# A two-layer decoder trunk: the first expert gather is split by token tile around the router, and ScalarE copies the residual into PSUM

## What was changed

In each layer, the router's logits of tile 1 go to another bank (ps[6]), the ranks of tile 0 are made as soon as tile 0 is routed, and its half of the first job's gather is issued in two parts, one ahead of the second half of tile 1's router product and one behind it; tile 1's half follows by itself when its own ranks are there. The four products with the identity that put the residual into PSUM are gone; ScalarE copies it there in four pieces of 128x512, among its other work, and the wait of the first down product counts them. ScalarE normalizes the rows of tile 1 after a small Exp (its table is loaded ahead), and a small Silu stands ahead of the expert loop. Within the first quart each job also issues tile 0's gather of a following job, whether there is one or not, in place of two `keep_clock` calls, and VectorE computes the gates after the first loop over jobs instead of ahead of it.

```diff
@@ -185,16 +185,15 @@
         ss1 = st[:, 72:76].rearrange("p (t k) -> p t k", t=T)
         ms1 = st[:, 76:80].rearrange("p (t k) -> p t k", t=T)
         rs1 = st[:, 80:84].rearrange("p (t k) -> p t k", t=T)
-        spare = st[:, 104:105]
+        spare = st[:, 110:118]
         ssf = st[:, 106:110].rearrange("p (t n) -> p t n", t=T)
         cmax, rnd = st[0:1, 88:96], st[0:1, 96:104]
         gs_ = st[:, 118:120]
         ex2, den, w1, w2 = st[:, 126:128], st[:, 128:130], st[:, 130:132], st[:, 132:134]
 
-        rt = scr[:, 1024:1024 + 6 * T * NE]
-        lg, lge, routed, second = (rt[:, T * NE * k:T * NE * (k + 1)].rearrange("p (t e) -> p t e", t=T)
-                                   for k in range(4))
-        best = rt[:, 4 * T * NE:6 * T * NE].rearrange("p (t k e) -> p t k e", t=T, k=2)
+        rt = scr[:, 1024:1024 + 3 * T * NE]
+        lg, lge, routed = (rt[:, T * NE * k:T * NE * (k + 1)].rearrange("p (t e) -> p t e", t=T) for k in range(3))
+        best = scr[:, 1536:1536 + 2 * T * NE].rearrange("p (t k e) -> p t k e", t=T, k=2)
         lgp = sb("lgp", [P, T, 8])[:, :, :]
         top = sb("top", [P, 2, T, 8])[:, :, :, :]
         where = sb("where", [P, 2, T, 8], U32)[:, :, :, :]
@@ -424,7 +423,7 @@
                         sp.dma_start(dn_room[1][1][n], down_dram[l, first + 1, :, 1, 512 * n:512 * n + 512]
                                      ).then_inc(landed, 16)
                     if q == 1:
-                        sp.wait_ge(residual_done, l + 1)
+                        sp.wait_ge(residual_done, 2 * T * (l + 1))
                     sp.dma_start(xs[:, :, :].rearrange("p c n -> p (c n)"),
                                  down_dram[l, first].rearrange("p c n -> p (c n)")).then_inc(landed, 16)
                     return
@@ -654,7 +653,8 @@
                     else:
                         pe.wait_ge(xr[n][t], h + 1)
                     for j in range(4):
-                        i = tr(ps[2 * t + h][:, P * j:P * j + P], v[:, 4 * h + j, :], ident[:, :])
+                        i = mm(ps[2 * t + h][:, P * j:P * j + P], v[:, 4 * h + j, :], ident[:, :], is_transpose=True,
+                               start=(j == 0 or n in (0, 2)), stop=True, skip_group_check=True)
                     i.then_inc(xT_ready, 1)
 
             def project0():
@@ -873,11 +873,6 @@
                     m = out_product(l, 1, 1, c)
                 m.then_inc(wo_ready, 1)
 
-            def residual(t, n):
-
-                return mm(ps[2 * t + n][:, :], ident[:, :], xs[:, t, 512 * n:512 * n + 512], start=True, stop=False,
-                          skip_group_check=True)
-
             def router_product(l, t, chunks):
                 if t == 0:
                     pe.wait_ge(wr_ready, l + 1)
@@ -886,7 +881,7 @@
                         pe.wait_ge(hT_ready, 6 * l + 4 + t + 1)
                     if c == C // 2 * (1 - t):
                         pe.wait_ge(xT_act[l], t + 1)
-                    m = mm(ps[4 + t][:, 0:NG + NE], hT[:, c, P * t:P * t + P], wr[:, c, :],
+                    m = mm(ps[(4, 6)[t]][:, 0:NG + NE], hT[:, c, P * t:P * t + P], wr[:, c, :],
                            start=(c == 0), stop=(c == C - 1))
                 if C - 1 in chunks:
                     m.then_inc(lg_ready[l], 1)
@@ -963,34 +958,48 @@
 
             def route(l):
                 router_product(l, 1, range(C // 2))
+                pe.wait_ge(routed_ready[l], 1)
+                mm(ps[6][:, 2 * NE:3 * NE], tri, routed[:, 0, :], start=False, stop=True, skip_group_check=True
+                   ).then_inc(ranks_ready[l], 1)
                 transpose_x(2 * l + 1, 1, (1,))
-                residual(0, 0)
+                pe.wait_ge(pick_ready[l], 1)
+                pe.wait_ge(hp_ready[l], 1)
+                gather_tile(l, 0, range(C // 2))
                 router_product(l, 1, range(C // 2, C))
-                residual(0, 1)
-                residual(1, 0)
-                residual(1, 1).then_inc(residual_done, 1)
-
-                pe.wait_ge(routed_ready[l], 1)
-                mm(ps[6][:, 0:NE], tri, routed[:, 0, :], start=True, stop=True)
-                mm(ps[6][:, NE:2 * NE], ones, routed[:, 0, :], start=True, stop=False)
+                gather_tile(l, 0, range(C // 2, C))
+                keep_clock(1, 7)
                 pe.wait_ge(routed_ready[l], 2)
-                mm(ps[6][:, NE:2 * NE], tri, routed[:, 1, :], start=False, stop=True
-                   ).then_inc(ranks_ready[l], 1)
+                mm(ps[6][:, 2 * NE:3 * NE], ones, routed[:, 0, :], start=True, stop=False)
+                mm(ps[6][:, 2 * NE:3 * NE], tri, routed[:, 1, :], start=False, stop=True).then_inc(ranks_ready[l], 1)
                 mm(ps[7][:, 0:NE], ones, routed[:, 0, :], start=True, stop=False)
-                mm(ps[7][:, 0:NE], ones, routed[:, 1, :], start=False, stop=True
-                   ).then_inc(counts_ready[l], 1)
+                mm(ps[7][:, 0:NE], ones, routed[:, 1, :], start=False, stop=True).then_inc(counts_ready[l], 1)
+
+            def gather_tile(l, t, chunks=range(C)):
+
+                for c in chunks:
+                    m = mm(ps[4 + c // 4][:, P * (c % 4):P * (c % 4) + P], hp[:, t, P * c:P * c + P],
+                           pick[:, t].rearrange("p e s -> p (e s)"), start=(t == 0 and c % 4 == 0), stop=(t == 1),
+                           skip_group_check=True)
+                    if t == 1 and c % 4 == 3:
+                        m.then_inc(xg_ready[l][c // 4], 1)
 
             FIRST, LAST = 0, QUARTS - 1
 
-            def gather_gate_up(l, q, half, gen, job):
-
-                pe.wait_ge(pick_ready[l], job + q + 1)
+            def gather(l):
                 for c in range(C):
                     for t in range(T):
                         m = mm(ps[4 + c // 4][:, P * (c % 4):P * (c % 4) + P], hp[:, t, P * c:P * c + P],
                                pick[:, t].rearrange("p e s -> p (e s)"), start=(t == 0), stop=(t == 1))
                     if c % 4 == 3:
                         m.then_inc(xg_ready[l][c // 4], 1)
+
+            def gather_gate_up(l, q, half, gen, job):
+
+                pe.wait_ge(pick_ready[l], job + q + 2)
+                if q is FIRST:
+                    gather_tile(l, 1)
+                else:
+                    gather(l)
 
                 if half == 0 and q is not FIRST:
                     pe.wait_ge(gu_early, 4 * 16 * (l + 1))
@@ -1009,12 +1018,18 @@
                     if c == C // 2 - 1:
                         m.then_inc(gu_half[l], 1)
                 m.then_inc(a_done[l], 1)
-                keep_clock(1, 5)
+                if q is FIRST:
+
+                    pe.wait_ge(pick_ready[l], job + 3)
+                    gather_tile(l, 0)
+                else:
+                    keep_clock(1, 5)
                 pe.wait_ge(hid_ready[l], job + 1)
                 for c in range(FC):
                     m = tr(ps[7][:, P * c:P * c + P], hid[:, c, :], ident[:, :])
                 m.then_inc(hidT_ready[l], 1)
-                keep_clock(1, 5)
+                if q is not FIRST:
+                    keep_clock(1, 5)
 
             def dn_at(at):
                 return [[[w_dn[:, at, e, c, 512 * n:512 * n + 512] for n in range(2)] for c in range(FC)]
@@ -1100,6 +1115,7 @@
                     gather_gate_up(l, FIRST, 0, gen, job)
                     pe.wait_ge(bounds_ready[l], 1)
                     pe.reg_load(end, bounds[0:1, l, 1:2])
+                pe.wait_ge(residual_done, 2 * T * (l + 1))
                 with pe.Fori(0, end) as job:
                     down_combine(l, FIRST, job)
 
@@ -1141,28 +1157,51 @@
         def _(act):
             A = nc.scalar.activation
 
+            def squares(n, t):
+                if n == 0:
+                    act.wait_ge(x_loaded[t], 16)
+                else:
+                    act.wait_ge(xr[n][t], 2)
+                A(junk[n][t], xs[:, t, :], ACT.Square, accum_out=ss[:, t:t + 1]).then_inc(ss_ready, 1)
+
+            def root(n, t):
+                act.wait_ge(rec_ready, 2 * n + t + 1)
+                A(rstd[:, t:t + 1], ms[:, t:t + 1], ACT.Sqrt).then_inc(rstd_ready, 1)
+
             def square_sums(n):
                 for t in range(T):
-                    if n in (1, 3) and t == 1:
-                        act.wait_ge(xT_ready, 4 * n + 3)
-                        nc.scalar.copy(hT[:, 0:4, P:2 * P], ps[2][:, :].rearrange("p (c s) -> p c s", c=4)
-                                       ).then_inc(xT_act[n // 2], 1)
-                    if n == 0:
-                        act.wait_ge(x_loaded[t], 16)
-                    else:
-                        act.wait_ge(xr[n][t], 2)
-                    A(junk[n][t], xs[:, t, :], ACT.Square, accum_out=ss[:, t:t + 1]).then_inc(ss_ready, 1)
-                    if n in (1, 3) and t == 0:
-                        act.wait_ge(xT_ready, 4 * n + 2)
-                        nc.scalar.copy(hT[:, 4:8, 0:P], ps[1][:, :].rearrange("p (c s) -> p c s", c=4)
```

(90 more changed lines are left out.)

## The computation

```python
def hier_moe(h, w_group, b_group, w_expert, b_expert, w_gate, w_up, w_down):
    t = h.reshape(-1, D)
    gp = softmax(t @ w_group + b_group)
    grp = argmax(gp); pg = gp[grp]                      # one group of 4 for each token
    el = (t @ w_expert + b_expert).reshape(N, 4, 8)[grp]
    pv, pi = top_k(softmax(el), 2)                      # two experts of its 8
    w = pg * pv / sum(pv)
    out = sum over experts e of gates[:, e] * ((silu(t @ w_gate[e]) * (t @ w_up[e])) @ w_down[e])

def reference(x, ...):
    for layer in range(2):
        x = x + mixer(rms_norm(x, attn_norm[layer]))
        x = x + hier_moe(rms_norm(x, ffn_norm[layer]), ...)
    return rms_norm(x, final_norm)
```

## Baseline

| what | value |
|---|---|
| time, median of 3 runs | 678.78 us (678.68 to 679.35) |
| profiled execution, its own time | 678.27 us |
| its span | 676.5 us |
| PE busy | 606.6 us, 90% |
| DVE busy | 220.7 us, 33% |
| ACT busy | 172.9 us, 26% |
| DMA | 230.42 MB, mean 341 GB/s |
| chain that ended last | PE 64%, DMA 28%, DVE 3%, ACT 2% |

### One profiled run, no edit

How to read it: one execution, slowest core, us unless ns; L and a number is a source line. 1 busy time by engine, 2 the same in 40 slices (tenths; PEclk the granted TensorE clock), 3 DMA queues, 4 the chain that set the end, 5 groups by cost and what they waited for, 6 DMA issues and landing times.

```text
span 676.5 us, 9442 instructions
## 1 busy us (share of the span) xinstructions
PE 606.6 (90%) x3436; PEld 293.5 (43%) x3436; DVE 220.7 (33%) x734; ACT 172.9 (26%) x452; POOL 14.1 (2%) x27
## 2 busy tenths in 40 slices
PE   6999999999994959599899999999999687599895
PEld 3444565464441414153426766464244143144431
DVE  1787667143120112112123774151221110111222
ACT  2101366253010111011124875162111110011113
POOL 3010000000000000000000200000000000000000
PEclk9999999999997979699999999999999797989998
DMA  9916796638999999999999992661989999999993
GB/s 331 370 8 265 284 420 251 271 135 323 411 421 419 422 421 420 421 422 420 414 348 308 416 386 108 266 246 51 398 344 423 415 421 422 421 421 419 421 401 137
DMA packets 66683, 230.42 MB, mean 341 GB/s; under 512 B 24912, under 2 KB 24912, under 8 KB 45520
## 3 DMA queue, kind: packets, MB, share of 16 engines
q1 hardware_dynamic: 65824, 229.73, 86.0%
q10 hardware_dynamic: 816, 0.11, 0.1%
HBM read 228.78 MB, written 1.05 MB: 340 GB/s over the span
## 4 chain that ended last, share of the span: by engine, by line
PE 64%; DMA 28%; DVE 3%; ACT 2%; SPq 2%; issue 1%; ACTq 0%; DVEq 0%
DMA weights<-in_moe_w_down 21%; PE ps L1026 11%; PE ps L1004 8%; PE ps L818 8%; PE ps L729 7%; DMA xs<-in_moe_w_down 6%; PE ps L990 4%; PE ps L1032 4%; PE ps L672 3%; PE ps L737 2%; PE ps L768 2%; PE ps L909 2%; PE ps L767 1%; PE ps L783 1%; PE ps L657 1%
## 5 line engine op out<-in xcount | busy, mean ns | idle before, releaser
L1004 PE MATMUL ps<-weights,scr 128*32 128x512 f32 x1088 | 120.2, 594 | 3.9 <-DMA weights<-in_moe_w_up 3.9
L1026 PE MATMUL ps<-weights,scr 128*32 128x512 f32 x480 | 76.4, 679 | 45.3 <-DMA weights<-in_moe_w_down 29.4
L1004 PEld LDWEIGHTS ps<-weights,scr 128*32 128x32 f32 x1088 | 33.8, 110 | 77.2 <-issue 75.4
L990 PEld LDWEIGHTS ps<-scr,vh 128*128 128x128 f32 x544 | 63.1, 192 | 9.4 <-issue 6.1
L1032 PE MATMUL ps<-scr 128*128 128x512 f32 x136 | 63.4, 607 | 2.7 <-DVE scr L1761 1.6
L990 PE MATMUL ps<-scr,vh 128*128 128x128 f32 x544 | 63.9, 276 | 1.4 <-DVE scr L1724 0.8
L818 PE MATMUL ps<-weights,room 128*128 128x512 f32 x128 | 59.3, 594 | 0.0
L1026 PEld LDWEIGHTS ps<-weights,scr 128*32 128x32 f32 x480 | 15.8, 118 | 84.4 <-issue 77.2
L1743 DVE TENSOR_TENSOR scr<-scr,ps 128x256 f32<-128x256 f32 x17 | 10.2, 602 | 108.7 <-ACT scr L1306 108.7
L1303 ACT ACTIVATE scr<-ps,gcol 128x128 f32<-128x128 f32 x68 | 19.4, 368 | 94.6 <-PE ps L990 94.6
L1032 PEld LDWEIGHTS ps<-scr 128*128 128x128 f32 x136 | 24.3, 189 | 41.0 <-issue 36.0
(11 more groups left out here) (244 smaller groups left out, 711.8 us busy)
## 6 DMA issues: line engine op xcount, KB each, us to landing
weights<-in_moe_w_gate SPq DMA_DIRECT2D x60, 1024.0 KB, 14.0
weights<-in_moe_w_up SPq DMA_DIRECT2D x60, 1024.0 KB, 16.0
weights<-in_moe_w_down SPq DMA_DIRECT2D x48, 1024.0 KB, 18.2
weights<-in_ev_w_in SPq DMA_DIRECT2D x5, 2048.0 KB, 17.7
weights<-in_moe_w_down SPq DMA_DIRECT2D x16, 512.0 KB, 15.7
weights<-in_ev_w_out SPq DMA_DIRECT2D x2, 2048.0 KB, 11.6
xs<-in_moe_w_down SPq DMA_DIRECT2D x4, 1024.0 KB, 14.2
weights<-in_moe_w_gate SPq DMA_DIRECT2D x8, 512.0 KB, 12.4
```

What stands on the lines that cost most here:

```text
L990: m = mm(ps[4 + c // 4][:, P * (c % 4):P * (c % 4) + P], hp[:, t, P * c:P * c + P], pick[:, t].rearrange("p e s -> p (e s)"), start=(t == ...
L1004: m = mm(ps[6][SLOTS * e:SLOTS * e + SLOTS, :], xgT[:, c, SLOTS * e:SLOTS * e + SLOTS], w_gu[:, GU_AT[half][e // 2], e % 2, :, c, :], star ...
L1026: m = mm(ps[4 + n][SLOTS * e:SLOTS * e + SLOTS, :], hidT[:, c, SLOTS * e:SLOTS * e + SLOTS], dn[e][c][n], start=(c == 0), stop=(c == FC - 1))
```

## Forecast, written ahead of the run

The expert stage was taken as bound by its one weight stream, which stalls for the first quart's gate and up products. Gains 0.9 + 0.9 + 1.3 - 0.4 = 2.7 us gave 676.1 us, range 674.5 to 678.4.

## Measured

New time over old: 0.9966, so close to no change.

The changed kernel takes 676.97 us (median of 20 runs) beside 679.13 us (20 runs) of the kernel before: ratio 0.9966, 95% interval 0.9958 to 0.9974, so 1.8 to 2.9 us less. The forecast was 676.1 us. Three executions far above the rest, all in the timing of the last experiment (1566 us, and 792 and 791 us of the kernel before), are slow ones and stand in none of its figures.

What follows compares the result with a forecast made beforehand.

Steps and rivals of the forecast that it cites:

- the time follows the start of the first quart's products: Expert stage, both layers: the weight stream waits for first-quart gate and up products to free buffers, so their start counts.
- an earlier gate product in layer 0 is so much time won: Layer 0, first quart: products start near 155.5 us, 0.9 us earlier, and the sum counts 0.9 us for it.
- surplus gather: Layer 1, behind the first quart's last job: delays the first down products by about 0.6 us; 0.4 in the sum.
- ScalarE would take over as what the first gate products wait for: Ahead of the gate products: TensorE ready near 154.1 us, ScalarE's added work ends at 154.3, then xgT scalings take 1.1.
- Two jobs in layer 1: Layer 1, between first-quart jobs: 0.86 us of unused products go, half the 3.57 us gather moves under VectorE's wait; 1.3 us gained.
- The way to slower that was named: ScalarE ahead of xgT: longer queue, Identity behind Exp loads another 1.28 us table per layer; with surplus gather 680.3 us; chance 0.08.

Runs made afterwards that it cites:

- the last experiment: Kernel before, with only a small Exp and its 1.28 us table load put ahead of scaling tile 1's rows: 679.60 us, ratio 1.0004.

## Review

### Why the prediction came out right, and which steps of it missed

The measured outcome: 2.2 us less, 676.97 instead of 679.13 us (1.8 to 2.9 by the interval). **Its main cause is layer 1, whose first quart has two jobs: there the first down products start 2.1 us earlier behind the layer's transposes (38.65 instead of 40.8), and the weight loads behind them keep that lead** (one of the queue's later down loads goes out 71.6 us in instead of 73.8). With the gather whole again in layer 1 alone, those down products started 43.6 us in and the kernel took 681.6 us: 4.9 us later, 4.6 us more. At that rate layer 1's 2.1 us are worth 2.0 of the 2.2. To layer 0 this leaves 0.2 us, and with layer 1 taken at 2.0 the interval of the time allows anything from -0.2 to 0.9.

**That the time follows the start of the first quart's products: right in layer 1, half the story in layer 0.** In layer 1 TensorE's products set the time from the router to the second quart, as the stream stands still between the jobs. In layer 0 the gate products started 1.6 us earlier, and the stream had moved 15.7 MB after 50 us instead of 15.8 (16.1 in a further run with the same code in layer 0, which would be 0.7 us ahead). The forecast counted only the loads that wait for these products. It left out the down loads of the second quart, which wait for the normalized rows of tile 1, since one of them overwrites what the rows are made from. A table load of 1.28 us was put ahead of those rows, and the loads went out at 151.41 us instead of 150.06. There the stream ran dry: its busy share in the microsecond from 151.71 is 0.24, in the same place before 0.92. With the table load behind the rows, and nothing else changed, the share there was 0.80, the stream moved 16.45 MB in 50 us and the median was 676.15 us. So the step of the forecast that missed is that an earlier gate product in layer 0 is so much time won: 0.9 us was forecast for it, about 0.2 is left to it.

What the late loads cost in time is not shown as firmly as that they leave a hole. The times of the run with early loads and of the changed kernel have intervals that overlap (0.9934 to 0.9971 and 0.9958 to 0.9974 of the kernel before), and the late rows put by themselves into the kernel before gave a ratio of 1.0004 (0.9992 to 1.0016), less than the 1.3 us expected of them. There the hole behind the gate products, 2.1 us of three, shrank to 1.0, probably because loads that start late also end late. Part of the time that layer 0 lacks may also be its surplus gather: its first down products start only 1.0 us earlier behind the transposes (27.0 instead of 28.0), where the gate products gained 1.6. No run takes the surplus gather alone out; with it in place and the loads early the stream was ahead all the same.

**That ScalarE would take over as what the first gate products wait for: right, but mis-sized.** TensorE was to be ready near 154.1 us (the terms given add up to 154.2), and tile 1's gather ended at 154.49. ScalarE was forecast to be free at 154.3 us and was free at 153.7. From the end of tile 1's root (147.92) its chain is 1.28 for the first load, 0.20 for the small Exp, 1.95 for the rows, 0.17 for the two Exps, 0.48 for the copy, 1.30 for the second load, 0.20 for the small Silu and 0.13 for the last copy, with 0.05 between: 0.6 less than the forecast, whose single terms are mostly not given. The products started 1.6 us earlier in layer 0 and 1.25 in layer 1, where 0.9 was forecast for each. Layer 1 gets less because its first root needs a table load of 1.28 us more; ScalarE's rows and two residual copies then stand ahead of a copy that the second half of a router product needs, and from there on everything is 0.46 us later than in layer 0 (tile 1's root at 9.47 us behind the transposes instead of 9.01). The lines of layer 0 of the changed kernel:

```profile
153.64 1.14 ACT L1345 ACTIVATE scr<-ps,gcol 128x128 f32<-128x128 f32 x4
154.83 7.07 PE L1013 MATMUL ps<-weights,scr 128*32 128x512 f32 x64 [0.34 <-ACT scr L1345]
```

The tag of the second line names ScalarE: TensorE had been idle 0.34 us since tile 1's gather ended at 154.49 (2.05 us from 152.44), and began 0.05 us behind the end of the last scaling (154.78).

**Two jobs in layer 1: 1.3 us more between them, forecast.** The second job's gate products came 13.0 us behind the first's before (467.94 - 454.92) and 11.45 after (466.10 - 454.65): 1.6 us. **The surplus gather, forecast to delay layer 1's down products by 0.6 us at a price of 0.4,** delayed them by 0.7: from the second job's gate products to the down products it is 10.6 us instead of 9.9. Layer 1 in sum: 1.25 + 1.6 - 0.7 = 2.1 us, forecast 1.8.

**The way to slower that was named, a further table load for an Identity behind an Exp, did not happen.** In the changed kernel the rows' Identity ran straight behind the Exp (149.24 and 149.35 us) with no load between. The Trainium skill's page "ScalarE: Activation LUTs", section "Table sets: the hidden batching unit", says that cheap functions such as identity are in every table set; the trace agrees. The fear was not empty: in the kernel before, a load of 1.28 us does stand ahead of the Identity scalings of every job of the first quart (at 152.38 us in layer 0, at 450.80 and 464.31 in layer 1), hidden under the gather; with the small Silu ahead of the loop it is gone. The same page of the Trainium skill, section "What ACT_TABLE_LOAD costs", gives 1283 ns for a load, which is the row's 1.28 us, and a drain of about 1.38 us beside it; here the load began 0.02 us behind the root's end and the next activation 0.02 us behind the load's, so such a drain lay on neither side of it, and the measurement decides.

**The two halves of the change need each other.** With the gather split but the residual products back on TensorE the kernel took 679.15 us, the time of the kernel before: they take 3.6 us where VectorE's routing leaves TensorE about 1.6 us (in the changed kernel the early gather ends at 149.6 us and the ranks begin at 151.2), and tile 1's gather starts 1.8 us later. With the residual on ScalarE but the gather whole, TensorE stood idle while VectorE routed tile 1, its granted clock fell to 0.50, and the gather took 6.12 us instead of 3.84 (5.47 when this was done in layer 0). Even at full clock it would have ended only 0.4 us earlier than before, an estimate from its start 13.5 us behind the transposes instead of 14.0.

So the total was near (2.2 measured, 2.7 forecast) in part by luck: layer 1 gave 2.1 instead of 1.8, and layer 0 about 0.2 instead of 0.9.

### What to carry to other kernels

When work is moved ahead of something on an engine, follow every waiter on that something, the DMA queue's too: here a table load of 1.28 us, put in front of the rows to have it out of the way, held back loads that had nothing to do with it, and the stream stood still for some 0.7 us. Count the bytes that a saturated stream has moved at a fixed time behind a common landmark of both traces: that hints in one number whether an earlier start will last. Two traces of the same code differed by 0.4 MB, about 1 us, so read beside it where the stream stands still. And when filler products leave TensorE, see what is left between its idle stretches: here real work moved into the gap (the early half of the gather) kept the clock at 1.00 as the residual products had done.

### What the runs showed of the hardware that was not expected

In both runs without the early half of the gather TensorE stood idle for 0.87 us, ran 1.05 us of router products and a pair of unused ones, stood idle for 1.45 us, and ran short rank products; the granted clock then stood at 0.50 (1.2 GHz), and the 32 products of a gather took 6.12 and 5.47 us instead of 3.84. In the changed kernel, with the two parts of tile 0's gather around the router product and a wait of 0.55 us ahead of the ranks, the clock stayed at 1.00.

A small activation that brings a table load delayed the rows behind it by 1.35 us, and the gap from the load's end to the next activation is 0.02 us.
